# Other interleaving strings for the streams of a two-block transformer stack, on all four compute engines

## The edit

The four strings of the weave are replaced: both of the first block's layers and both of the second's. No generator, no instruction, no buffer and no DMA changes; what changes is how many steps of one stream come before a step of another, on all four compute engines.

```diff
 ORDER_A = [
-    "adddaddadddadddadaadddgagadaggadggdagddagaggaggadgagaddgaggdggdaaggdaaggaadadagagdgdaggagggdgaggdggaadaaggdaagda"
-    "gagaagadagaagdggaagdagaagaggadaadaagadadaggaadaadadaagdagaadadgagaadaaddaggagadgaagdaadadaddagg",
-    "dddaadaddaddgdgddadagddagdddaggadagdddagddagddgadgdgddaddgggdagdggdggdaagdaggadgdadaddggaadaggaadggdagddgaagdgad"
-    "gddaaagdgagdadaaddgdgdgagadgggadaaggdggddgdgaggadgagdagdaggdaggaggggdg"]
+    "ddaaadddddddddadaggdagdgdaggdgddaddagaggggdgaggadgadgadggaadagaaaadggaadgdaadagagagadgggdaaggagdggagdgaadggdaa"
+    "gdaggagaaggadagdaadaaggadaaagaaadaaadaaggaadgaadagaagdagdagaagdggadaadaadadaagdggaagadadadaddaggg",
+    "dddaddaddaddgdgadaaaadggddddadddaddggaddgdgddagaddagdaddaagggddggddgaggdadggagdgaagggdgaddagagaddggggaddagadgd"
+    "agdadgadgdgdgdggdgaggadgdaagdgadggagdagdaddggagaagggdadgaadaggagdgdagdgg"]
 ORDER_B = [
-    "dfddddfdfdfffddfddfddffddfddffddffdfdfdffdcfdcdfdfccdcfdfdfdffdfcccfdccfcdfccfcffcdfdccfcffcdccfdfffffcfcfffccfc"
-    "cdcfdcfcdcdffcfcfffffcdfffdcfdddffff",
-    "dfddddfdfdfffddfdfdddffddfddfdfdffdfdfdffdfddcfdcfdcfdfdfdcffccccdcffdcccfcfcdfcfcfdfccfdccfcfdfcdcfcfffcffcffcc"
-    "fcfcdcffdcddcfffcffffdfdfdddffffcfff"]
+    "dfddddfffffdddfdfddfddfdfddffddfffddfffdddfcdfdfdfdfdcdfdffccfcffcfdfccfffcffcfdfdcfcfcffcdcfccfcfdffccfccdccf"
+    "ddfccccdffdcdcccffffffcfcfcffcdffffdddfd",
+    "dfddddfffffddfddfddfddfdfddffddfffddfffdddfcdfdfdfdfdcdfdfffccfcffdfcccffffcfcfdfdccfcfffcffccdccffcccdffdcccc"
+    "cdfccdddcffcccfffdffffcfcdffcffdffdddf"]
```

More of the change, by code:

```diff
@@ L55 @@
 ORDER_A = [
-    "adddaddadddadddadaadddgagadaggadggdagddagaggaggadgagaddgaggdggdaaggdaaggaadadagagdgdaggagggdgaggdggaadaaggdaagda"
-    "gagaagadagaagdggaagdagaagaggadaadaagadadaggaadaadadaagdagaadadgagaadaaddaggagadgaagdaadadaddagg",
-    "dddaadaddaddgdgddadagddagdddaggadagdddagddagddgadgdgddaddgggdagdggdggdaagdaggadgdadaddggaadaggaadggdagddgaagdgad"
-    "gddaaagdgagdadaaddgdgdgagadgggadaaggdggddgdgaggadgagdagdaggdaggaggggdg"]
+    "ddaaadddddddddadaggdagdgdaggdgddaddagaggggdgaggadgadgadggaadagaaaadggaadgdaadagagagadgggdaaggagdggagdgaadggdaa"
+    "gdaggagaaggadagdaadaaggadaaagaaadaaadaaggaadgaadagaagdagdagaagdggadaadaadadaagdggaagadadadaddaggg",
+    "dddaddaddaddgdgadaaaadggddddadddaddggaddgdgddagaddagdaddaagggddggddgaggdadggagdgaagggdgaddagagaddggggaddagadgd"
+    "agdadgadgdgdgdggdgaggadgdaagdgadggagdagdaddggagaagggdadgaadaggagdgdagdgg"]
 ORDER_B = [
-    "dfddddfdfdfffddfddfddffddfddffddffdfdfdffdcfdcdfdfccdcfdfdfdffdfcccfdccfcdfccfcffcdfdccfcffcdccfdfffffcfcfffccfc"
-    "cdcfdcfcdcdffcfcfffffcdfffdcfdddffff",
-    "dfddddfdfdfffddfdfdddffddfddfdfdffdfdfdffdfddcfdcfdcfdfdfdcffccccdcffdcccfcfcdfcfcfdfccfdccfcfdfcdcfcfffcffcffcc"
-    "fcfcdcffdcddcfffcffffdfdfdddffffcfff"]
+    "dfddddfffffdddfdfddfddfdfddffddfffddfffdddfcdfdfdfdfdcdfdffccfcffcfdfccfffcffcfdfdcfcfcffcdcfccfcfdffccfccdccf"
+    "ddfccccdffdcdcccffffffcfcffcdffffdddfd",
+    "dfddddfffffddfddfddfddfdfddffddfffddfffdddfcdfdfdfdfdcdfdfffccfcffdfcccffffcfcfdfdccfcfffcffccdccffcccdffdcccc"
+    "cdfccdddcffcccfffdffffcfcdffcffdffdddf"]
 def plan_a(l):
```

## The computation

```python
def trunk_layer(x, ctx, c, c_ctx, p, ang_r, ang_c, need_ctx):
    shift, scale, gate = split(silu(c) @ w_ada + b_ada, 3)          # likewise for ctx
    h = x * (1 + scale) + shift
    (a_q, a_k, a_v, a_g, g_q, g_k, g_v, g_af, g_ab, g_g,
     s_u, s_v, s_g, m_a, m_g, m_s) = split(h @ w_in)
    y_attn = blocked_attention(rope(norm(a_q)), [kc, kl], [vc, vl]) * silu(a_g)
    y_gla = finish(gla_scan forward + gla_scan backward) * silu(g_g)  # chunks of 64
    y_sgu = sgu(s_u, s_v) * silu(s_g)
    m = sigmoid(m_a) * (y_attn @ w_br_attn) + sigmoid(m_g) * (y_gla @ w_br_gla) \
        + sigmoid(m_s) * (y_sgu @ w_br_sgu)
    return layer_norm(ALPHA * x + gate * (m @ w_out))

def hybrid_mixer(h, ...):                                            # second block, x += this
    qkv, z_a, a_lg, b_lg, cf_val, cf_glu, z_b, gate_lg = split(h @ w_in)
    q, k, v = split(silu(depthwise_conv(qkv, 5 taps)))
    o = gated_delta(q, k, v) + flipped gated_delta                   # a triangular solve per chunk
    y_a = (norm(o) * silu(z_a)) @ w_dn_out
    u = silu(layer_norm(depthwise_conv(cf_val * sigmoid(cf_glu), 31 taps)))
    y_b = (u * silu(z_b)) @ w_cf_out
    return (gate0 * y_a + gate1 * y_b) @ w_out
```

## The kernel as it stood

| What | Value |
|---|---|
| Time, median of 3 runs | 1532.09 us (1531.6 to 1532.83) |
| Time of the profiled execution | 1532.09 us |
| Span of the profiled execution | 1530.3 us |
| TensorE matmul (PE) busy | 1491.9 us, 97% |
| TensorE weight load (PEld) busy | 1123.3 us, 73% |
| VectorE (DVE) busy | 755.5 us, 49% |
| ScalarE (ACT) busy | 429.2 us, 28% |
| GpSimd (POOL) busy | 287.6 us, 19% |
| DMA queue q1, share of 16 engines | 31.3% |
| Mean granted TensorE clock | 0.996 |

### Its profile

How to read it: one execution, slowest core, us unless ns; L and a number is a source line. 1 busy time by engine, 2 the same in 40 slices (tenths; PEclk the granted TensorE clock), 3 DMA queues, 4 the chain that set the end, 5 groups by cost and what they waited for, 6 DMA issues and landing times.

```text
span 1530.3 us, 20417 instructions
## 1 busy us (share of the span) xinstructions
PE 1491.9 (97%) x8416; PEld 1123.3 (73%) x8416; DVE 755.5 (49%) x1546; ACT 429.2 (28%) x846; POOL 287.6 (19%) x314
## 2 busy tenths in 40 slices
PE   6999999999999999999999999999999999999997
PEld 2577776554788884655977988588888858888883
DVE  1266656642634333533745631356887215679621
ACT  1132454323121220122336330134333213423310
POOL 0223203200566441122111202110100011010010
PEclk9999999999999999999999999999999999999999
DMA  9542224300122213421332352533232233232221
GB/s 370 225 165 111 111 110 166 135 31 20 63 96 106 100 57 102 152 110 55 110 111 110 111 221 110 195 115 121 111 112 106 109 150 145 110 129 99 105 110 42
DMA packets 17376, 184.31 MB, mean 120 GB/s; under 512 B 2306, under 2 KB 2818, under 8 KB 4740
## 3 DMA queue, kind: packets, MB, share of 16 engines
q1 hardware_dynamic: 17284, 183.01, 31.3%
HBM read 181.95 MB, written 1.05 MB: 120 GB/s over the span
## 4 chain that ended last, share of the span: by engine, by line
PE 89%; ACT 3%; DVE 3%; issue 2%; DMA 2%; POOL 1%; SPq 0%; POOLq 0%; ACTq 0%; DVEq 0%
PE ps L850 85%; PE ps L905 3%; DVE arena L1933 2%; DMA arena<-in_wf 2%; POOL arena L2607 1%; DVE arena L1927 0%; ACT L1887 0%; ACT L1885 0%; ACT arena L1459 0%; DVE arena L2134 0%; DVE arena L1930 0%; ACT arena L1885 0%; ACT arena L1771 0%; ACT L1773 0%; ACT L1771 0%
## 5 line engine op out<-in xcount | busy, mean ns | idle before, releaser
L850 PE MATMUL ps<-arena 128*128 128x256 f32 (+9 forms) x7924 | 1443.6, 365 | 28.1 <-DMA arena<-in_wf 13.5
L850 PEld LDWEIGHTS ps<-arena 128*128 128x128 f32 (+5 forms) x7924 | 1070.2, 178 | 368.7 <-issue 236.4
L2607 POOL TENSOR_TENSOR arena<-arena 128x256 f32<-128x256 f32 (+6 forms) x254 | 254.5, 1021 | 808.9 <-DVE arena L1933 374.2
L1933 DVE SCALAR_TENSOR_TENSOR arena<-arena 128x256 f32<-128x256 f32 (+4 forms) x482 | 237.8, 544 | 115.1 <-ACT arena L1486 21.2
L1459 ACT ACTIVATE arena<-ps 128x512 f32<-128x512 f32 (+3 forms) x312 | 148.9, 499 | 485.7 <-PE ps L850 410.6
L1927 DVE TENSOR_TENSOR arena<-arena 128x1024 f32<-128x1024 f32 (+12 forms) x253 | 205.8, 838 | 150.8 <-ACT arena L1459 83.2
L1927 DVE TENSOR_TENSOR arena<-ps,arena 128x512 f32<-128x512 f32 (+16 forms) x141 | 59.9, 449 | 123.8 <-PE ps L850 115.3
L1933 DVE SCALAR_TENSOR_TENSOR arena<-arena,ps 128x256 f32<-128x256 f32 (+2 forms) x109 | 47.2, 445 | 132.6 <-PE ps L850 90.7
L905 PEld LDWEIGHTS ps<-arena 128*128 128x128 f32 x488 | 55.8, 141 | 28.2 <-issue 18.3
L905 PE MATMUL ps<-arena 128*128 128x128 f32 x488 | 72.2, 278 | 1.3 <-DVE arena L1927 0.7
L1933 DVE SCALAR_TENSOR_TENSOR arena<-ps,arena 128x128 f32<-128x128 f32 (+2 forms) x86 | 30.8, 407 | 82.6 <-PE ps L850 82.2
(11 more groups left out here) (96 smaller groups left out, 308.2 us busy)
## 6 DMA issues: line engine op xcount, KB each, us to landing
arena<-in_wf SPq DMA_DIRECT2D x69, 2048.0 KB, 8.0
arena<-in_wf SPq DMA_DIRECT2D x22, 1024.0 KB, 7.8
arena<-in_wf SPq DMA_DIRECT2D x2, 1152.0 KB, 7.7
arena<-in_xinT SPq DMA_DIRECT2D x2, 1024.0 KB, 16.0
arena<-in_xin SPq DMA_DIRECT2D x4, 512.0 KB, 3.8
arena<-in_rp SPq DMA_DIRECT2D x2, 1024.0 KB, 8.4
arena<-in_consts SPq DMA_DIRECT2D x1, 1410.0 KB, 21.1
arena<-in_pa SPq DMA_DIRECT2D x2, 532.0 KB, 9.8
```

What stands on the lines that cost most here:

```text
L850: return e.matmul(o, l, r, start=start, stop=stop, skip_group_check=True)
L1933: return e.scalar_tensor_tensor(out=o, in0=x, scalar=s, in1=y, op0=op0, op1=op1)
L2607: return e.tensor_tensor(o, x, y, op)
```

## Forecast, written ahead of the run

The prediction took TensorE to bound the woven stretches, with an estimated 12 us of idle time there. Regaining a third, 4 us, gave 1532 - 4 = 1528 us, with a range of 1519 to 1540 us.

## Measured

Slower: a run takes 0.56% more time than it did.

| | before | after |
|---|---|---|
| Time, median of 5 runs | 1532.83 us (1531.6 to 1535.61) | 1543.2 us (1540.02 to 1546.22) |
| Ratio to before, 95% interval | | 1.0056 (1.0043 to 1.0069) |
| Span of the profiled execution | 1530.3 us | 1542.9 us |
| PE busy / PEld busy | 1491.9 / 1123.3 us | 1491.6 / 1125.4 us |
| DVE / ACT / POOL busy | 755.5 / 429.2 / 287.6 us | 754.8 / 430.0 / 287.9 us |

The kernel is slower by 8.6 us by the ratio (0.0056 of 1532.8; 6.6 to 10.6). That is also the distance of the means, 1533.2 us of five executions before and 1541.8 us of all eighteen on record after; the two medians of five in the table lie 10.4 us apart. The two profiled executions differ by 12.6 us. Every engine is busy as long as before and the mean clock is the same: what grew is the time in which TensorE stands still, from 1530.3 - 1491.9 = 38.4 us to 51.3 us.

What follows compares the result with a forecast made beforehand.

Steps and rivals of the forecast that it cites:

- The bound and its limits: Woven stretches: TensorE bounds them, no instruction is added or removed, and only TensorE's idle time there can be gained.
- a third of the idle pool as regained: Four woven stretches: the new strings win back 4 us of TensorE's estimated 12 us of idle time.
- the pool: TensorE's idle time in the four woven stretches, an estimated 12 us, with about 3 us in the remaining stretches.
- a softmax or gating step of ScalarE: First woven stretch, 36 to 140 us: one thing named as ending TensorE's single waits of about 1 us.
- The other side: Four woven stretches: scan or delta-rule chains stop TensorE for about 1 us each, 1540 us; slower by over 0.2%: 0.30.

## Review

### Why the prediction was wrong

**The main cause.** The kernel became slower by 8.6 us (ratio 1.0056, 1.0043 to 1.0069) because TensorE, which is the bound and works in order, meets dependent steps with less independent work between them. Its busy time is the same (1491.9 and 1491.6 us) and its idle time grew from 38.4 to 51.3 us. In the second block the new strings put the delta rule's first transposes next to each other and leave a later step of it without cover, at 1.7 us of waits a layer. They also take four of six projection steps out of the delta rule's triangular inversion, a chain of dependent 64x64 matmuls, where TensorE then stands for 2.8 to 2.9 us a layer instead of 0.2 to 0.9 us. With only the first 45 letters of the second block's strings changed (47 in the second layer) the kernel took 1536.8 us, with only the letters behind them changed 1539.2 us, against 1533.4 us of the kernel before in the same runs (ratios 1.0031 and 1.0041, clear of 1 by their intervals). Each time the waits of the changed piece appeared (in the second layer's inversion 1.8 of 2.8 us) and those of the other piece did not. The first block's strings alone gave 1533.2 us, +2.0 us (-0.2 to +4.0), which the times alone do not tell from nothing; in the trace its first layer lost 4.5 us and its second gained 1.2 us.

**The bound and its limits: right but for 1.2 us.** The prediction held that TensorE bounds the woven stretches, that the change moves no work, and that only idle time could be gained or made. Busy times and the time between the stretches (209.13 and 209.12 us) bear the first two out, and the loss is idle time. The one gain is not: the first block's second layer became 1.2 us shorter at 0.56 and 0.54 us of idle time, because the same 2014 matmuls were busy for 378.5 us instead of 379.7 us.

**The step that failed: a third of the idle pool as regained.** The prediction added up some 12 us of idle time in the four woven stretches and took 4 us of it as won, giving 1528 us. The size of the pool was about right (13.6 us), but instead of shrinking by 4 us it doubled to 26.9 us. Nothing in the rows supported a gain: a pool of idle time bounds what an order can win and says nothing of what another order will do. The strings before left single waits under 1.5 us, so a displaced step would seem more likely to open a wait than to close one; that is an argument, and no run tested it. Nearly all of the old waits came back after, with new ones beside them. One wait of the pool was also misread: the 1.3 us that it took for a softmax or gating step of ScalarE are for the layer's scaled and shifted input, made ahead of the weave, where no string reaches, and they stand in both traces. Had the prediction put each of the second block's waits of 0.2 to 1.4 us against the steps that the new strings move there, it would have found none of them relieved; all of them are there after as well. The Trainium skill, "Perfetto Trace Analysis", section "Optimization Strategy", tells to go about it by the single gap: to find the gaps on the engine that one optimizes for, and the semaphore and instruction behind each. Here the trace names what ended most of them, and nothing for those that it marks "issue" (4.1 us before and 6.6 us after, over the span).

**What was seen and not priced.** The prediction noted that the second block's strings group the delta rule's first steps, and gave this no price. It is a loss that the old trace bears out: between the first transposes there stood sixteen projection matmuls, 3.6 us each time, and when these went TensorE waited 0.46 and 0.76 us there.

**The other side: right in kind, near in size.** The prediction's strongest way to a slower time was that the latency chains of the scan and the delta rule, met earlier, would stop TensorE a few times for about 1 us each in each of the four woven stretches, with later weight loads, for 1540 us. That came in three of the four (+4.3, +5.1 and +5.3 us), at 0.2 to 1.7 us a wait, with a weight load's wait of 2.5 us (1.0 before) and some waits of attention beside the scan's. It had been given a chance of 0.30, and the range ended at 1540 us where the time was 1543.2 us.

**What the dependence looks like.** Two simple reasons fell. In the second block, moving only the projection steps cost 24.4 us, a part of it by a lower clock (0.989 in its profile), and moving only the convolution's steps 13.2 us. Together that is far more than both moved at once, 10.4 us by the traces. With the changed strings there and seven projection steps put back into the inversion, its waits went (0.8 us left of 2.9 us), and the kernel took 1550.4 us, 17.8 us above before, since TensorE then waited for VectorE in the solve behind (4.3 and 4.8 us). A projection step covers a wait only where it stands; a convolution step makes VectorE late for the delta rule where it stands, and needs such a cover there.

**What stays open.** The first block's second layer gained its 1.2 us of busy time in two traces alike; why its matmuls took less is not shown. The first layer's loss was seen in two traces but not taken apart by a run. What TensorE waited for in the longest gap of the inversion (1.46 us) is not shown, and neither is which engine's order counts, as every run changed the order on all four.

### What to carry to other kernels

When a bounding engine is 97% busy and a change only reorders its queue, the idle time is about the ceiling of the gain (here 1.2 us of busy time was won beside it) and bounds no loss: price every dependent step whose cover of independent work is taken away by the wait that the trace shows for such a round trip. Independent work is a fixed supply, so a wait filled in one place can open in another, as it did here; judge an order by whole places, with every engine's share in it, and test it by exchanging pieces whose counts of steps agree. Look first for the places where the new order has fewer independent steps between dependent ones: in the second block both places that lost show in the strings.

### What the runs showed of the hardware

The span of one and the same kernel follows its mean granted clock: the kernel before took 1532.4 to 1533.1 us at 0.994 and 1527.9 to 1529.8 us at 0.998 over thirteen executions, some 3 to 4 us for 0.004. A drop follows short waits that come close together, but not each time. With the second block's strings changed but for their first 45 letters (47 in the second layer), the stretch of four waits of 0.5 us for the convolution's mean products reads so (stretch, length, busy PE, PEld, DVE, ACT, POOL, clock, DMA):

```profile
1190.00:1195.00 5.00, 2.94 (x8) 1.37 (x8) 0.45 (x2) 2.05 (x5) 0.00 (x0) 0.81 0.01 2
1195.00:1200.00 5.00, 5.00 (x13) 3.92 (x13) 1.82 (x3) 3.07 (x4) 0.00 (x0) 0.51 0.00 0
```

PE is busy for 2.94 of 5 us, the granted clock falls, and in the next 5 us it is at 0.51, its lower level of 1.2 GHz, though PE is then fully busy. The 154 matmuls behind it took 36.10 us, and 33.51 us in the second layer of the same execution, where the same four waits left the clock at full: 2.6 us for a drop. The Trainium skill, "TensorE: Matmul & The Clock Gate", section "A second HAM failure mode: psum-queue depth-cycling", tells of such a cost from short idle times between groups of matmuls. The trace agrees in the first layer, with its 0.51 behind the four waits, and shows none in the second.
